# Moving the skip term of an SSD branch to GpSimd, and one VectorE addition over two PSUM banks

**Profile.** The page is one execution under the profiler, slowest core; times in us unless marked ns, Lnnn a source line. Parts: engine busy times, 40 slices in busy tenths (PEclk is TensorE's granted clock), DMA queues, the critical chain, the costliest instruction groups (busy, mean ns, idle before and its releaser), DMA issues.

```text
span 714.9 us, 14794 instructions; the slowest of 8 cores (711.2 to 714.9 us)
## 1 busy us (share of the span) xinstructions
PE 579.8 (81%) x4764; PEld 422.2 (59%) x4764; DVE 432.9 (61%) x913; ACT 360.3 (50%) x731; POOL 145.4 (20%) x229
## 2 busy tenths in 40 slices
PE   1656867799888987898789888987899689648893
PEld 1444644578566855685568556855685578327431
DVE  3364445675766577557755775677567757687232
ACT  2666355745654466346644664466446546531120
POOL 5211002512300230023002300230021112234211
PEclk9977888999989999999999999999999889958897
DMA  8998991200220022002200130005010412643001
GB/s 238 342 257 190 159 174 37 92 1 2 79 100 1 2 73 105 2 1 74 105 2 1 68 110 1 2 10 165 6 30 32 133 31 60 152 119 105 22 30 40
DMA packets 16327, 56.39 MB, mean 79 GB/s; under 512 B 4566, under 2 KB 5369, under 8 KB 13820
## 3 DMA queue, kind: packets, MB, share of 16 engines
q1 hardware_dynamic: 12332, 38.57, 18.0%
q0 software_dynamic: 3776, 16.84, 10.2%
q10 hardware_dynamic: 144, 0.04, 0.1%
HBM read 50.63 MB, written 13.35 MB: 89 GB/s over the span
## 4 chain that ended last, share of the span: by engine, by line
PE 57%; DVE 13%; issue 12%; ACT 11%; DMA 2%; POOL 1%; DVEq 1%; SPq 0%; ACTq 0%; POOLq 0%
PE pb L774 15%; PE pb L561 11%; PE pb L797 8%; PE pb L786 7%; PE pb L662 3%; PE pb L638 3%; DMA wbrg<-w_units 2%; PE pb L824 2%; DVE xsT L1280 2%; ACT L990 2%; DVE cacc L1280 2%; DVE xr L1280 2%; PE pb L920 1%; ACT eb L990 1%; DVE xn L1505 1%
## 5 line engine op out<-in xcount | busy, mean ns | idle before, releaser
L561 PE MATMUL pb<-xnT,w_in_bf 128*128 128x256 bf16 (+1 forms) x1216 | 169.1, 294 | 47.4 <-ACT xsT L990 18.1
L561 PEld LDWEIGHTS pb<-xnT,w_in_bf 128*128 128x128 bf16 (+1 forms) x1216 | 120.0, 104 | 84.8 <-issue 57.5
L774 PE MATMUL pb<-xnT,w_in_bf 128*128 128x256 bf16 x1024 | 128.5, 281 | 2.8 <-DVE tmp L1515 2.6
L774 PEld LDWEIGHTS pb<-xnT,w_in_bf 128*128 128x128 bf16 x1024 | 101.5, 100 | 19.8 <-issue 4.3
L1692 POOL TENSOR_TENSOR mrgT<-tg 128x256 bf16<-128x256 f32 x64 | 51.1, 798 | 207.5 <-DVE tg L1280 205.4
L990 ACT ACTIVATE th<-pb 128x512 f32<-128x512 f32 x64 | 38.0, 594 | 89.9 <-PE pb L774 89.8
L1280 DVE SCALAR_TENSOR_TENSOR tg<-th,pb 128x512 f32<-128x512 f32 x64 | 43.8, 684 | 57.3 <-PE pb L786 45.4
L797 PE MATMUL pb<-wout,mrgT 128*128 128x512 bf16 x256 | 59.6, 387 | 0.5 <-POOL mrgT L1692 0.5
L1280 DVE SCALAR_TENSOR_TENSOR xsT<-xbc_raw,par,xsT 128x256 f32<-128x256 f32 x96 | 52.3, 545 | 7.6 <-ACT xbc_raw L990 0.5
L990 ACT ACT_TABLE_LOAD x35 | 44.9, 1283 | 11.0 <-DMA xt<-xp 6.8
L990 ACT ACTIVATE xbc_raw<-pb 128x256 f32<-128x256 f32 x48 | 18.5, 385 | 59.4 <-PE pb L561 59.0
(11 more groups left out here) (236 smaller groups left out, 954.4 us busy)
## 6 DMA issues: line engine op xcount, KB each, us to landing
xt<-xp SPq DMA_DIRECT2D x16, 512.0 KB, 4.0
xr<-xp SPq DMA_DIRECT2D x16, 512.0 KB, 4.0
yp<-xr POOLq DMA_DIRECT2D x16, 512.0 KB, 3.1
wout<-w_units SPq DMA_DIRECT2D x4, 1024.0 KB, 14.3
w_in_bf<-w_in POOLq DMA_DIRECT2D x4, 1024.0 KB, 24.4
w_in_bf<-w_units SPq DMA_DIRECT2D x3, 1024.0 KB, 21.0
wbrg<-w_units SPq DMA_DIRECT2D x2, 1024.0 KB, 18.6
wbrs<-w_units SPq DMA_DIRECT2D x2, 1024.0 KB, 22.0
```

What stands on the lines that cost most here:

```text
L561: ins = eng.matmul(bank[b][0:m, 0:SC], lhsT=w_cols(name, kc, c0, m), rhs=xnT[s % 3][:, kc, :], start=kc == 0, stop=kc == 7)
L774: ins = eng.matmul(bv[:, j, :], lhsT=w_cols(gate, kc, (m % 4) * 128, 128), rhs=xnT[s % 3][:, kc, :], start=kc == 0, stop=kc == 7)
```

**Timings so far.**

| what | value |
|---|---|
| time, median of 3 runs | 717.04 us (716.64 to 719.07) |
| time of the profiled execution | 716.46 us |
| span of the profiled core, slowest of 8 | 714.9 us (cores 711.2 to 714.9) |
| PE / weight load busy | 579.8 us (81%) / 422.2 us (59%) |
| VectorE busy | 432.9 us (61%), 913 instructions |
| ScalarE busy | 360.3 us (50%) |
| GpSimd busy | 145.4 us (20%), 229 instructions |
| chain that ended last | PE 57%, VectorE 13%, issue 12%, ScalarE 11% |

**Reference program.**

```python
def mixer_layer(x, ...):
    ...
    xbc_c, buf_new = causal_conv(xbc, buf, conv_w, conv_b)
    xbc_c = jax.nn.silu(xbc_c.astype(f32))
    xs, Bm, Cm = jnp.split(xbc_c, [...], axis=-1)
    ...
    xs_h = xs.reshape(Bsz, L, SSD_HEADS, SSD_HEADDIM)
    y, h_new = ssd_recurrence(xs_h, dt, A, Bh, Ch, h0.astype(f32))
    y = y + d_skip.astype(f32)[:, None] * xs_h
    y = y.reshape(Bsz, L, SSD_INNER) * jax.nn.silu(z.astype(f32))
    y = rmsnorm(...)          # by group, with ssd_norm_g
    merged = jax.nn.sigmoid(gate_a) * (o @ w_br_gla) + jax.nn.sigmoid(gate_b) * (y @ w_br_ssd)
    out = x + merged @ w_out
```

**Patch.** The four multiply-and-add operations of `y1_step` become one addition over both banks of Y. The product of the skip factor and x, which they also formed, is written over x itself by a new GpSimd step, `dx_step`, run at the place of `at`. The counts on `y1_ok` go from four to one a slot.

```diff
             def y_step(s, ci):
                 c = 2 * s + ci
                 for g in range(2):
-                    claim(B_Y[g], ("y1_ok", 4 * c + 2 * g + 2))
+                    claim(B_Y[g], ("y1_ok", c + 1))
...
                 if cc < 4:
                     q.wait_ge("xtok_ps", 2 * (s - 1))
-                    q.wait_ge("y1_ok", 8 * (s - 1))
+                    q.wait_ge("y1_ok", 2 * (s - 1))
...
             def y1_step(s, ci):
                 c, sl = 2 * s + ci, slice(ci * 128, (ci + 1) * 128)
-                q.wait_ge("par", 16)
                 q.wait_ge("y_ps", c + 1)
                 q.wait_ge("yg_ok", c)
                 q.wait_ge("ysq_ok", c)
-                for cc in range(4):
-                    stt(y1[:, cc, :], xsT[s % 2][:, cc, sl], dskc[:, cc:cc + 1], bank[B_Y[cc // 2]][:, (cc % 2) * 128:(cc % 2 + 1) * 128],
-                        ALU.mult, ALU.add, "y1_ok")
+                q.wait_ge("dx_ok", c + 1)
+                tt(y1[:, :, :].rearrange("p (b cc) i -> p b cc i", b=2), pair(B_Y, 256).rearrange("p b (cc i) -> p b cc i", cc=2),
+                   xsT[s % 2][:, :, sl].rearrange("p (b cc) i -> p b cc i", b=2), ALU.add, "y1_ok")
...
             def yz_step(s, ci):
                 c, sl = 2 * s + ci, slice(ci * 128, (ci + 1) * 128)
                 q.wait_ge("z_ok", 4 * s + 4)
-                q.wait_ge("y1_ok", 4 * c + 4)
+                q.wait_ge("y1_ok", c + 1)
...
+            def dx_step(s, ci):
+
+                c, xc = 2 * s + ci, xsT[s % 2][:, :, ci * 128:(ci + 1) * 128]
+                q.wait_ge("par", 16)
+                q.wait_ge("xtok_ps", c + 1)
+                eng.tensor_tensor(out=xc, in0=xc, in1=dskc.unsqueeze(2).broadcast_to([128, 4, 128]), op=ALU.mult).then_inc(S["dx_ok"], 1)
...
-            run_steps({"xn": xn_step, "ebl": ebl_step, "halo": halo, "mrg": mrg_step, "fsq": fsq, "fin": fin, "gates": first_gates, "late": late_weights, "fold": fold,
+            run_steps({"at": dx_step, "xn": xn_step, "ebl": ebl_step, "halo": halo, "mrg": mrg_step, "fsq": fsq, "fin": fin, "gates": first_gates, "late": late_weights, "fold": fold,
```

More of the change, by code:

```diff
@@ L43 @@
        "x_ps", "xraw_ok", "xtap_ok", "conv_ok", "xsil_ok", "halo_ok", "g_ps", "g_ok", "z_ps", "z_ok"]
-    + ["v_ps", "v_ok", "kt_ps", "kt_ok", "cum_ps", "ccol_ok", "bcu_ps", "diff_ok", "dec_ok", "ecum_ok", "xtok_ps", "xdt_ok",
+    + ["v_ps", "v_ok", "kt_ps", "kt_ok", "cum_ps", "ccol_ok", "bcu_ps", "diff_ok", "dec_ok", "ecum_ok", "xtok_ps", "xdt_ok", "dx_ok",
        "sc_ps", "scm_ok", "at_ps", "at_ok", "o_ps", "osq_ok", "t1_ok", "kv_ps", "S_ok", "Sbf_ok", "osum_ps",
@@ L1924, in load_S @@
                     q.wait_ge("xtok_ps", 2 * (NSC - 1))
-                    q.wait_ge("y1_ok", 8 * (NSC - 1))
+                    q.wait_ge("y1_ok", 2 * (NSC - 1))
                 else:
```

**Effect.** Run time stayed within half a per cent, down by 0.39%.

Over 14 runs of either kernel, taken in turn, the kernel before took 716.86 us (median). The changed kernel took 0.9961 of that, 95% interval 0.9945 to 0.9976, so about 714.1 us: 2.8 us less. (Four of its 14 runs had a die at a lower clock; the ratio leaves them out.) The profiled execution took 713.80 us, the span of its slowest core was 712.2 us, and the cores took 706.7 to 712.2 us.

A forecast was written before the change was run, and what follows sets the result against it. The prediction took VectorE to carry the chain of waits in second slots, though PE is busiest. From 717.0 us it took 2.9 us for seven second slots and gave back 0.4 us for ScalarE: 714.5 us, range 712.3 to 718.0.

The forecast's parts named there:

- Nothing in the second slot hides the four operations: Second slot of a superchunk: the waits run through VectorE's four y operations, 1.11 us together, so the path loses what they lose.
- 0.42 us a slot, from a VectorE product of the same shape: y1 in second slots: one operation shaped like the t1 product, 0.69 us, replaces 1.11 us; 2.9 us over superchunks 0 to 6.
- The last superchunk's 0.4 us: Second slot of the last superchunk: the shorter y1 may add 0.4 us of gain.
- Take off 0.4 us, since ScalarE carries the chain behind: Right behind VectorE's part of the second slots: ScalarE carries the chain and catches 0.4 us of the gain.
- No gain in the first slots: First slots: the merge keeps PE on the chain and y1 falls between gate products, so nothing is counted.
- The multiply is free: New GpSimd multiply, near 1.03 us: can start some ten microseconds before y1 asks for it, so y1 should not wait.
- The other side, contention at each of 16 multiplies: Each multiply slows VectorE on the path by about 0.46 us: 7.4 us lost, about 721.5 us; slower had chance 0.13.

**Why the prediction was right.**

The forecast was 714.5 us; the ratio gives 714.1 us. Each of the 8 superchunks of 256 tokens is done in two slots of 128, and y1 is the step of a slot that adds the skip term to y. **The main cause is the shorter VectorE stretch of y1 in the second slots of superchunks 1 to 7, where VectorE carries the chain: 1.11 us became 0.68 us, and these slots fell by about as much.** Measured from one normalised y to the next, with TensorE's granted clock full through the slot, the second slot of superchunk 5 went from 33.46 to 33.03 us, and that of superchunk 7 went from 31.47 to 31.04 us on every core. With VectorE's four multiply-and-adds put back, factor 1, and the multiply left on GpSimd, the slot of superchunk 5 was 33.46 us and the kernel took 0.9997 (0.9985 to 1.0010) of the time before: nothing of the gain was left. With the one addition made twice the kernel took 1.0064 (1.0047 to 1.0082).

Point by point:

- *Nothing in the second slot hides the four operations.* Right for superchunks 1 to 7: from y to ScalarE's square the chain lost 0.43 us. Wrong for superchunk 0, which the sum counted in: there the chain went through PE, and VectorE's wait for PE grew from 1.13 to 1.49 us, so that the stretch from y1 to the scans stayed at 11.9 us.
- *0.42 us a slot, from a VectorE product of the same shape.* Right. The row it was read from has bf16 and not f32 as its input in SBUF; the new addition took 0.68 us all the same. At full clock the second slots of superchunks 1 to 6 lost 0.35 to 0.56 us each and 2.6 us together, as they did in the mean of the cores with their half-clock stretches in (198.3 to 195.8 us; at half clock TensorE is granted 1.2 in place of 2.4 GHz). The last superchunk's 0.4 us, which the prediction named and left out of its sum, came too: 0.43 us.
- *Take off 0.4 us, since ScalarE carries the chain behind.* Not seen: the slots fell by the whole 0.43 us. What was given back came from elsewhere, in superchunk 0: four scans (running sums along the tokens) on VectorE, which run beside GpSimd's fold of the norm weights into the branch weights, grew from 4.00 to 4.9 us. Without the fold they take 1.37 us in either kernel. The chain goes through them (0.57 us from their end to the end of the slot, in both kernels), so about 0.9 us was lost. The loss is in the first of them: it took 0.42 us where it started 0.03 us ahead of a GpSimd operation, and 1.33 us where it started 0.07 us behind one. The scans grew wherever the one addition stood, with and without the multiply (without it on seven of eight cores), and in no kernel with four operations or with the addition doubled; so the shift against the fold goes with the shorter addition, and not with the multiply.
- *No gain in the first slots.* Not contradicted: the slot of superchunk 1 took 35.16 us before and after, and the others differ by their half-clock stretches (six slots together 222.6 and 221.8 us; 220.8 us with the four old operations back, a kernel that gained nothing).
- *The multiply is free.* Right. It took 1.03 us, ended ten microseconds before y1, and with it left out, and the skip factor with it, the kernel took 0.9952 (0.9936 to 0.9968) of the time before, against 0.9961 with it.
- *The other side, contention at each of 16 multiplies.* It did not come: convolution blocks took 1.66 us alone and 2.14 us beside the merge, as before, and the second slots were no shorter without the multiply. Contention was there, but between the scans and the fold. The Trainium skill (SBUF — State Buffer, section "Who interferes with whom") says that a VectorE operation with two inputs in SBUF contends with a GpSimd operation that reads SBUF, and that one with at most one such input, outside the modes that use both ports, does not. The trace agrees: the scans and the convolution have two such inputs and were lengthened; the new addition takes one operand from PSUM and took 0.68 to 0.69 us in all 16 slots, in eight of which a GpSimd operation ran beside it. The operations of VectorE that the multiply fell beside in superchunks 1 to 6 also have one operand in PSUM.

That the total came out so close is in part luck. The superchunk counted too many and the one left out cancel, and the 0.4 us taken off for ScalarE stood in for 0.9 us lost in the scans.

What the slots bring is 2.6 + 0.4 - 0.9 = 2.1 us. The rest of the measured 2.8 us is not settled: it is within the interval (1.7 to 3.9 us), and the half-clock stretches move by more. The end of the program behind the last normalised y was 1.2 us shorter after (74.3 and 73.1 us), but it was just as short with the four old operations back, so this is no effect of the change. With the addition made in four pieces the same limit shows: y took 0.87 us, the six second slots together lay in between (196.3 us), and the time, 0.9950 (0.9934 to 0.9967), was no higher than that of the one addition; there the scans took 4.00 us, which is 0.9 us of it, and one pair of slots (the second of superchunk 1 and the first of superchunk 2) took 69.6 us at full clock on every core, against 71.07 to 71.34 us with half-clock stretches.

**What to carry to other kernels.**

Price a change slot by slot, between two marks that stand in every slot, on cores whose granted clock is full there: 0.43 us showed in this way to a hundredth where whole runs differ by a microsecond. Work that leaves the engine on the chain counts in full only in the slots in which that engine is on the chain; look at the first and the last slot on their own. To tell what VectorE saved from the move of work that came with it, put the old operations back with a factor of 1 and leave the move: that gives the old duration back, where another form of operation (0.87 us in place of 1.11) does not. And where two engines run side by side, a change of a few tenths upstream can turn the order in which they start: here 0.1 us cost 0.9 us.

**What the runs showed of the hardware.**

In these traces a long wait of PE at the end of a superchunk is often followed by a stretch at half clock, which falls on what comes next. Busy time by stretch of the kernel after, around the end of a superchunk (length; busy us and instructions of PE, weight load, VectorE, ScalarE and GpSimd; granted clock, DMA share, GB/s):

```profile
352.00:361.00 9.00, 5.06 (x39) 3.39 (x38) 6.31 (x19) 8.14 (x19) 1.19 (x2) 1.00 0.16 59
363.00:365.50 2.50, 2.50 (x14) 1.75 (x13) 0.14 (x1) 0.84 (x2) 0.00 (x0) 0.50 0.00 0
367.00:376.00 9.00, 8.95 (x97) 7.34 (x95) 6.74 (x14) 4.09 (x6) 1.56 (x2) 1.00 0.01 2
```

PE is busy for 5.06 of 9 us, then its clock is 0.50, which is 1.2 GHz, then full, 2.4 GHz. It is not so each time: one superchunk later, on the same core, PE was busy for 5.33 of the corresponding 9 us and the clock stayed full. The cost depends on where the stretch lies. In the kernel before, the stretch at the end of superchunk 0 fell on matmuls behind which PE still waited 0.36 us for ScalarE, so it cost little if anything. With GpSimd's fold of the norm weights left out, which made VectorE's scans beside it 2.6 us shorter (4.00 to 1.37 us), it fell on 24 matmuls behind that wait, which took 4.46 us in place of 2.79 us, and the slot took 38.04 us on the six cores that had the stretch in it and 36.37 us on the two where it lay ahead: 1.67 us. So the shorter scans left the time at 0.9987 (0.9969 to 1.0005).

VectorE's operations have a part that does not grow with their size: with one operand in PSUM, 128x128 took 0.28 us and 128x512 took 0.68 us, which leaves 0.15 us (an estimate from these two). The Trainium skill (VectorE: DVE Perf Modes, the section on the TRN2 errata) also has a fixed cost for each instruction that reads SBUF, and the trace agrees that there is one. A merge saves less than that: four of these additions, one behind the other, took 0.87 us in all, so merging them into one saved 0.19 us and not three times 0.15. The other 0.24 us came with the form: a multiply-and-add with a factor for each partition took 0.34 us at 128x128 where the plain addition took 0.28 us. With a constant in place of that factor an operation of this kind (`tg`, which adds 1 and multiplies, 128x512, one operand in PSUM) took 0.68 us, as the plain addition did. That it is the factor for each partition and not the second step that costs is likely by this, and no run shows it at 128x128.
